# Right-hand buffers 96 bytes lower and the last stage's epsilon column behind its other buffers, in a hybrid encoder layer

## The chip, the cores and the metric

One NeuronCore of a Trainium2 chip. The metric is device time in microseconds of one execution of the whole program; the profile is of one execution, with TensorE (PE, its weight loads PEld), VectorE (DVE), ScalarE (ACT), GpSimd (POOL) and SyncE (SP).

## What is computed

One encoder layer on 512 tokens of width 1024 in float32. An RMS norm and an input projection feed three head groups (neighbourhood attention, a two-way gated recurrence, attention into 256 memory tokens), an output projection adds to x, and a second norm feeds PEER, a retrieval over 128 x 128 one-neuron experts; a last norm ends it. Cut to the part that fills most of the time:

```python
qp = (h @ w_query).reshape(B, T, PEER_HEADS, 2, PEER_QDIM // 2)
s = jnp.einsum('bthcd,hcnd->bthcn', qp, sub_keys)
top_s, top_i = lax.top_k(s, PEER_TOPK)          # per half, 16 of 128 keys
...                                              # 16 best of the 256 sums: eidx, gate
a = jax.nn.gelu(jnp.einsum('nd,ned->ne', xt, u[it]), approximate=False)
return jnp.einsum('ne,ned->nd', a * gt, v[it])  # 128 experts per token
```

## The kernel before

Five stages follow one another, each a function with its own block of engine programs: `build_mix` (projections, recurrence), `build_attention` (attentions, output projection, second norm), `build_routing` (query projection, top-k), `build_gates` (the chosen gates as a dense table) and `build_experts`.

Experts are worked in 128 tiles of 128 experts. u and v are read densely from memory in tiles of 512 KB. The last 256 tokens use every tile in full, with the gate table as a mask; for the first 256 tokens all activations are computed beforehand, and the chosen activations and v rows are gathered one token at a time.

Float32 operands that need precision are split into a float32r part and a float32r rest, so a product is three matmuls: hi x hi, lo x hi, hi x lo. ACT makes the hi part by a cast, DVE or POOL the rest by a subtraction. In `pe.matmul(out, a, b)`, a is the stationary operand, which a weight load of its own brings into the array, and b the moving one.

Lines that the prediction speaks of:
- L776, `project` in `build_mix`: input projections, stationary `w_hi` or `w_lo` (128 columns), moving `h_hi` or `h_lo` (512).
- L199, `first_acts`: activations of all 128 tiles for the first 256 tokens, during the end of attention, routing and gates. Stationary `h2hi` or `h2lo` (128 columns), moving `u_hi` or `u_lo` in four runs of 128 columns. The two pairs of u buffers are `u_hi`, `u_lo` and, under the names with `_early`, a second pair.
- L1569, in routing: stationary `wq_hi` or `wq_lo`, moving `h2hi` or `h2lo` (512).
- L1579 and L1746: scores in routing and one-hot products in gates, which stand between the blocks of L199.
- L2200 and L2201, `activations` in experts: for each of 8 slices k, stationary `u_hi` with moving `h2hi` (512 columns: rest and hi part of the last 256 tokens, put together at the stage's start), then stationary `u_lo` with moving `h2hi` (256).
- L2212, `outputs`: for four blocks, three matmuls with stationary `w_hi` or `w_lo` and moving `v_hi` or `v_lo` (512).
- L2234, `quad`: the gathered `rows` (moving, 512, float32) against `window` (stationary, 32 columns); 32 records in a round. L1224 is the output projection in attention, float32 as well.
- A round is four tiles; `over_rounds` runs 32. PE's order in a round is, four times, the next tile's activations and this tile's outputs, then two quads.
- ACT splits u at L2019 and v at L2024; DVE makes the rests at L2072 and L2077. SP loads u at L1935, v at L1924, gates at L1928, each after a wait that the slot is free.

SBUF is handed out as two stacks in each partition, one from the left (low addresses up), one from the right (high addresses down); each buffer is rounded up to 32 bytes. The right-hand stack begins at byte 229,344, which is 1791 x 128 + 96; it holds `x_sb`, `h2hi`, `h2lo` and `u_raw`, 16,384 bytes each. In `build_experts` the epsilon column `eps4` takes 32 bytes at 70,784 = 553 x 128, and all that is allocated after it lies 32 bytes past a multiple of 128.

Of the kernel before, what the change touches and what calls it, by code (L numbers as in the profile page):

```python
# [24 lines left out]
F32 = mybir.dt.float32  # L25
# [6 lines left out]
P = 128  # L32
# [175 lines left out]
def build_mix(nc, dram, keep, psum):  # L208
# [16 lines left out]
    with ExitStack() as ctx:  # L225
        def sb(name, shape, dt=F32):
            return ctx.enter_context(nc.sbuf_tensor(name, shape, dt))
# [28 lines left out]
        eps = sb("eps", [P, 1])  # L256
# [40 lines left out]
        def bank(n):  # L297
            return psum[:, n % BANKS, :]
# [5 lines left out]
        def await_emptied(eng, key):  # L304

            who, count = emptied[at[key]]
            eng.wait_ge(ev[who], count)
# [445 lines left out]
        def _(pe):  # L753
            wpos = [0]

            def weight_slots(k):

                slots = []
                for _ in range(k):
                    n = sorted(kv_job)[wpos[0]]  # L760
                    pe.wait_ge(s_w[n % WSLOTS], 16 * (n // WSLOTS + 1))
                    slots.append(n % WSLOTS)
                    wpos[0] += 1
                return slots

            def project(out, p):

                for second in range(2):
                    h = 2 * p + second
                    await_rest(pe, h)  # L770
                    for j in range(KD // 2):
                        k = second * (KD // 2) + j
                        if p == 0:
                            await_emptied(pe, ("hT", k, 0))
                        for a, b in ((w_hi, h_hi), (w_hi, h_lo), (w_lo, h_hi)):
                            last = pe.matmul(out, a[:, h % HALVES, j, :], b[:, k, :],  # L776
                                             start=(k == 0 and a is w_hi and b is h_hi), stop=(k == KD - 1 and a is w_lo))
                    if not second:
                        last.then_inc(s_half, 1)
                return last  # L780

            def run(n, key):
                kind, a, b = key
                out = bank(n)
                if kind == "mT":
                    if a == 0:
                        pe.wait_ge(s_xn, NT + MT)
                    for i in range(MT):
                        last = pe.transpose(out[:, i * P:(i + 1) * P], mem_sb[:, i, a * P:(a + 1) * P], ident[:])
                elif key in z_jobs:  # L790
                    last = project(out, z_jobs.index(key))
                elif kind == "mk":
                    for j, slot in enumerate(weight_slots(2)):
                        for k in range(KD):
                            last = pe.matmul(out[:, j * MEM:(j + 1) * MEM], wring[:, slot, k, :], mT[:, k, :],
                                             start=(k == 0), stop=(k == KD - 1))
                elif kind == "mv":
                    slots = weight_slots(2)
                    for m in range(MT):
                        for j, slot in enumerate(slots):  # L800
                            c = slice(m * MEM + j * P, m * MEM + (j + 1) * P)
                            for k in range(KD):
                                last = pe.matmul(out[:, c], mT[:, k, m * P:(m + 1) * P], wring[:, slot, k, :],
                                                 start=(k == 0), stop=(k == KD - 1))
                elif kind in ("navT", "iT"):
                    await_emptied(pe, ("nav" if kind == "navT" else "iz", a, 0))
                    for t in range(NT):
                        last = pe.transpose(out[:, t * P:(t + 1) * P], nvT[:, t * P:(t + 1) * P], ident[:])
                elif kind == "o":
                    hp = a  # L810
                    await_emptied(pe, ("x", 2 * hp + 1, NT - 1))
                    await_emptied(pe, ("lev", LEVELS, 2 * hp + 1))
                    for m in range(NT):
                        for s in range(2):
                            h = 2 * hp + s
                            last = pe.matmul(out[s * HD:(s + 1) * HD, :], v[:, m, h * HD:(h + 1) * HD],
                                             Am[:, s, m * T:(m + 1) * T], start=(m == 0), stop=(m == NT - 1))
                elif kind == "ms":
                    pe.wait_ge(s_osq, a + 1)
                    pe.wait_ge(s_late, 16 * len(late_consts))  # L820
                    last = pe.matmul(out, halves[:], osq[:, a, :], start=True, stop=True)
                return last

            def level_pair(n, lv, hp):

                if lv < LEVELS:
                    s = level_step(hp, lv)
                    pe.wait_ge(s_qk, 3 * (s + 1))
                    kt, qt = qk[:, s % RING, 1, :], qk[:, s % RING, 0, :]
                else:  # L830
                    pe.wait_ge(s_ksum, 1)
                    kt, qt = ksum[:, hp, :], q[:, hp, :]
                for t in range(NT):
                    c = slice(t * P, (t + 1) * P)
                    for side in range(2):
                        r = slice(HD * side, HD * side + HD)
                        last = pe.matmul(bank(n + side)[:, c], kt[r, c], qt[r, c], start=True, stop=True)
                        if t == NT - 1:
                            last.then_inc(pe_done, 1)

            def cross_pair(n, hp, m):

                if m == 0:
                    pe.wait_ge(s_ext, 6 * (hp + 1))
                others = [t for t in range(NT) if t != m]
                for t in others:
                    far = abs(t - m)
                    for side in range(2):
                        r = slice(HD * side, HD * side + HD)
                        kt = inter[r, hp, KF if t > m else KB, m * P:(m + 1) * P]  # L850
                        if far == 1:
                            qt = inter[r, hp, QF if t > m else QB, t * P:(t + 1) * P]
                        elif far == 2:
                            qt = ext[r, (t - 2) if t > m else (3 + t), :]
                        else:
                            qt = ext[r, 2 if t > m else 5, :]
                        last = pe.matmul(bank(n + side)[:, t * P:(t + 1) * P], kt, qt, start=True, stop=True)
                        if t == others[-1]:
                            last.then_inc(pe_done, 1)
# [8 lines left out]
            for n, job in enumerate(jobs):  # L868
                if job[0] == "hT":
                    continue  # L870
                if n >= BANKS:
                    who, count = emptied[n - BANKS]
                    pe.wait_ge(ev[who], count)
                second = (job[0] == "lev" and job[2] % 2) or (job[0] == "x" and job[1] % 2)
                if second:
                    if job[0] == "lev":
                        level_pair(n - 1, job[1], job[2] // 2)
                    else:
                        cross_pair(n - 1, job[1] // 2, job[2])
                    continue  # L880
                if job[0] in ("lev", "x"):
                    continue
                if job[:3] == ("mk", 0, 0):
                    await_emptied(pe, ("mT", KD - 1, 0))
                    await_emptied(pe, ("mT", KD - 2, 0))
                run(n, job[:3]).then_inc(pe_done, 1)


def build_attention(nc, dram, keep, psum):
# [928 lines left out]
def build_experts(nc, dram, keep, psum):  # L1818
# [18 lines left out]
    with ExitStack() as ctx:  # L1837
        def sb(name, shape, dt=F32):
            return ctx.enter_context(nc.sbuf_tensor(name, shape, dt))
# [6 lines left out]
        v_raw = sb("v_raw", [P, E, D])  # L1846
        v_hi = sb("v_hi", [P, 2, D], F32R)
        v_lo = sb("v_lo", [P, 2, D], F32R)
        eps = sb("eps4", [P, 1])
        g_in = sb("g_in", [P, 2, CH, 2, CHUNK])  # L1850
        wgt = sb("wgt", [P, 2, DENSE])
        pre = sb("pre", [P, 2, DENSE])
# [13 lines left out]
        std = sb("std4", [P, NT])  # L1866
        rstd = sb("rstd4", [P, NT])
        ss_half = sb("ss_half", [P, 2])
        part = sb("ss_part", [P, 1])

        s_u = [sem(f"u5_in{i}") for i in range(E)]
# [425 lines left out]
def build(nc, dram):  # L2297
    gates = nc.dram_tensor("gates", [T // CHUNK, NKEYS, NKEYS, CHUNK], F32).ap()
    acts = nc.dram_tensor("acts", [EARLY, NKEYS, T], F32).ap()
    with ExitStack() as ctx:  # L2300
# [26 lines left out]
        with ExitStack() as routed:  # L2327
            keep["chosen"] = sb(routed, "chosen", [P, 3, T])
            build_routing(nc, dram, keep, psum)
            build_gates(nc, dram, keep, psum)  # L2330
        build_experts(nc, dram, keep, psum)


# [32 lines left out]
```

## Time and profile before

| | us |
|---|---|
| median of 3 runs (1728.48 to 1731.12) | 1728.79 |
| span of the profiled execution | 1727.1 |
| PE busy in it | 1681.1 (97%) |
| DVE busy | 1132.2 (66%) |
| POOL busy | 857.4 (50%) |
| ACT busy | 763.1 (44%) |

Expert rounds run from about 880 us to the end, gates before that from 600, routing from 388. The page cuts the span into 40 slices: PE is at 9 tenths or more nearly everywhere from the second slice on, the granted clock at full level, and DMA at 9 tenths in 17 of the last 18 slices.

### The profile page before, as it was taken

What the parts mean: (1) busy time and instruction counts of PE and PEld (TensorE: products, weight loads), DVE (VectorE), ACT (ScalarE), POOL (GpSimd) and SP (SyncE); (2) the same over time, 40 slices, a digit from 0 to 9 for tenths busy, and PEclk for the clock granted to TensorE, in tenths of its full rate; (3) what the DMA queues carried; (4) which work ended last, traced back from release to release, by engine and by line L of the source; (5) the groups of instructions that cost most, each with busy time, mean ns of one, the idle gap of its engine ahead of it and who ended that gap; (6) DMA issues with size and microseconds to landing.
All of it is one profiled execution on the core that took longest, in us unless ns stands there. A gap on an engine that the chain in (4) does not pass through costs nothing. (4 is left out here: it accounts for less than half of the span.)

```text
span 1727.1 us, 27212 instructions
## 1 busy us (share of the span) xinstructions
PE 1681.1 (97%) x8912; PEld 1283.1 (74%) x8912; DVE 1132.2 (66%) x2449; ACT 763.1 (44%) x1199; POOL 857.4 (50%) x709
## 2 busy tenths in 40 slices
PE   6999999989999999999989999999999999999998
PEld 5877755567787878888877777777777777777775
DVE  3776765537887878888456566566565665665655
ACT  5454455444433345545444443444344444443443
POOL 2364240056878860000047656666566665565664
PEclk9999989999999999999999999999999999999999
DMA  4221260074444465777879999999999999999997
GB/s 177 100 92 62 50 196 1 17 253 147 164 166 146 159 217 162 253 267 267 292 256 367 338 352 340 329 359 331 328 361 328 339 356 333 334 354 329 338 352 274
DMA packets 210697, 426.72 MB, mean 247 GB/s; under 512 B 23232, under 2 KB 123712, under 8 KB 210496
## 3 DMA queue, kind: packets, MB, share of 16 engines
q1 hardware_dynamic: 159664, 272.87, 47.2%
q0 software_dynamic: 45056, 134.38, 20.3%
q10 hardware_dynamic: 5904, 18.56, 2.9%
q8 instruction: 38, 0.62, 0.2%
q14 instruction: 35, 0.29, 0.1%
HBM read 389.69 MB, written 36.04 MB: 247 GB/s over the span
## 5 line engine op out<-in xcount | busy, mean ns | idle before, releaser
L2200 PE MATMUL psum<-h2hi,u_hi 128*128 128x512 f32 x1016 | 365.4, 398 | 0.0
L2001 POOL DMA_INDIRECT rows<-in_peer_v,row_i x248 | 244.9, 988 | 213.4 <-PE psum L2234 147.5
L1976 POOL DMA_INDIRECT spot<-acts_first,spot_i x256 | 276.6, 1080 | 83.9 <-issue 79.0
L2201 PE MATMUL psum<-h2hi,u_lo 128*128 128x256 f32 x1024 | 287.3, 281 | 0.0
L2200 PEld LDWEIGHTS psum<-h2hi,u_hi 128*128 128x128 f32 x1016 | 190.7, 188 | 69.5 <-issue 24.3
L2029 ACT ACTIVATE gel<-pre 128x256 f32<-128x256 f32 x128 | 53.4, 417 | 404.5 <-DVE pre L2082 404.5
L2072 DVE TENSOR_TENSOR u_lo<-u_raw,u_hi 128x1024 fp32r<-128x1024 f32 x126 | 154.5, 1227 | 77.2 <-ACT u_hi L2019 76.6
L2212 PE MATMUL psum<-v_hi,w_hi 128*128 128x512 f32 x512 | 202.7, 396 | 2.4 <-DVE w_lo L2095 2.4
L2212 PE MATMUL psum<-v_hi,w_lo 128*128 128x512 f32 x512 | 202.7, 396 | 0.0
L2212 PE MATMUL psum<-v_lo,w_hi 128*128 128x512 f32 x512 | 202.6, 396 | 0.0
L2201 PEld LDWEIGHTS psum<-h2hi,u_lo 128*128 128x128 f32 x1024 | 194.0, 189 | 4.4
L2077 DVE TENSOR_TENSOR v_lo<-v_raw,v_hi 128x1024 fp32r<-128x1024 f32 x128 | 155.8, 1217 | 2.8 <-ACT v_hi L2024 2.8
L2082 DVE TENSOR_REDUCE pre<-psum 128x256 f32<-128x512 f32 x128 | 88.5, 691 | 96.4 <-PE psum L2201 94.7
L1447 POOL TENSOR_TENSOR u_lo<-u_raw,u_hi 128x1024 fp32r<-128x1024 f32 x32 | 79.1, 2482 | 126.6 <-ACT u_hi L1391 126.6
L2024 ACT CAST v_hi<-v_raw 128x1024 fp32r<-128x1024 f32 x128 | 133.5, 1043 | 3.9 <-DMA v_raw<-in_peer_v 3.1
L2019 ACT CAST u_hi<-u_raw 128x1024 fp32r<-128x1024 f32 x126 | 131.6, 1044 | 0.0
L1965 POOL MEMSET coef<- 128x4096 f32 x1 | 3.5, 3517 | 242.8 <-POOLq L1611 242.8
L2212 PEld LDWEIGHTS psum<-v_hi,w_hi 128*128 128x128 f32 x512 | 96.1, 188 | 26.1 <-DVE w_lo L2095 2.9
L2212 PEld LDWEIGHTS psum<-v_hi,w_lo 128*128 128x128 f32 x512 | 96.2, 188 | 23.2
L2234 PE MATMUL psum<-rows,window 128*32 128x512 f32 x992 | 112.9, 595 | 0.0
L199 PE MATMUL psum<-u_hi_early,h2hi 128*128 128x512 f32 x264 | 108.3, 410 | 2.7 <-POOL u_lo_early L1447 2.0
L2212 PEld LDWEIGHTS psum<-v_lo,w_hi 128*128 128x128 f32 x512 | 96.2, 188 | 17.4
(271 smaller groups left out, 3438.8 us busy)
## 6 DMA issues: line engine op xcount, KB each, us to landing
u_raw<-in_peer_u SPq DMA_DIRECT2D x256, 512.0 KB, 5.4
v_raw<-in_peer_v SPq DMA_DIRECT2D x128, 512.0 KB, 7.2
acts_first<-gel SPq DMA_DIRECT2D x64, 256.0 KB, 2.6
gates<-chunk ACTq DMA_DIRECT2D x32, 512.0 KB, 5.8
g_in<-gates SPq DMA_DIRECT2D x64, 256.0 KB, 8.3
wring<-in_w_in SPq DMA_DIRECT2D x24, 512.0 KB, 3.5
wq_raw<-in_w_query SPq DMA_DIRECT2D x16, 512.0 KB, 5.0
w_out<-in_w_out SPq DMA_DIRECT2D x1, 4096.0 KB, 14.1
```

The source lines that it names most:

```text
L199: last = pe.matmul(out, a[:, k, c], b[:, :, j], start=(k == 0 and i == 0), stop=(k == KD - 1 and i == 2))
L1976: pool.indirect_dma_start(spot[:, t:t + 1], None, spots, bass.IndirectOffsetOnAxis(ap=spot_i[:, t:t + 1], axis=0)).then_inc(s_spot, 16)
L2001: pool.indirect_dma_start(rows[:, slot, :], None, values, bass.IndirectOffsetOnAxis(ap=row_i[:, t:t + 1], axis=0)).then_inc(s_rows[q % PER ...
L2019: act.copy(u_hi[:, s % 2, :, :], u_raw[:, s, :, :]).then_inc(s_uhi, 1)
L2024: act.copy(v_hi[:, s % 2, :], v_raw[:, s, :]).then_inc(s_vhi, 1)
L2072: dve.tensor_tensor(u_lo[:, s % 2, :, :], u_raw[:, s, :, :], u_hi[:, s % 2, :, :].bitcast(F32), ALU.subtract).then_inc(s_ulo, 1)
L2077: dve.tensor_tensor(v_lo[:, s % 2, :], v_raw[:, s, :], v_hi[:, s % 2, :].bitcast(F32), ALU.subtract).then_inc(s_vlo, 1)
L2082: dve.tensor_reduce(pre[:, s % 2, :], psum[:, ACTS + s % 2, :].rearrange("p (a t) -> p t a", a=2), AX.X, ALU.add).then_inc(s_pre, 1)
L2200: pe.matmul(bank, u_hi[:, s % 2, k, :], h2hi[:, k, :], start=(k == 0), stop=False)
L2201: last = pe.matmul(bank[:, 0:DENSE], u_lo[:, s % 2, k, :], h2hi[:, k, GATHERED:T], start=False, stop=(k == KD - 1))
L2212: last = pe.matmul(psum[:, m, :], a[:, s % 2, t], b[:, s % 2, c], start=(kind == "first" and e == 0 and a is w_hi and b is v_hi), stop=(ki ...
L2234: last = pe.matmul(psum[j * COLS:(j + 1) * COLS, SUMS + half, :], window[:, z, j, :], row_of(kind, z, j)[:, c], start=(kind == "open" and ...
```

## The change

A buffer of 24 float32 a partition, `top_pad`, which nothing reads or writes, is allocated from the right at the end of `build_mix`, ahead of the other right-hand buffers and for the rest of the program; the allocation of `eps4` moves behind that of `ss_half`.

```diff
@@ build_mix, at its end
                 run(n, job[:3]).then_inc(pe_done, 1)
+    nc.alloc_sbuf_tensor("top_pad", [P, 24], F32, side="right")
@@ build_experts
         v_lo = sb("v_lo", [P, 2, D], F32R)
-        eps = sb("eps4", [P, 1])
         g_in = sb("g_in", [P, 2, CH, 2, CHUNK])
...
         ss_half = sb("ss_half", [P, 2])
+        eps = sb("eps4", [P, 1])
         part = sb("ss_part", [P, 1])
```

First byte in the partition, and its remainder by 128 before and after, worked out from sizes and order. Every slice that a matmul takes of these buffers begins at a multiple of 512 bytes (of `window`, 128) from the buffer's first byte, so each operand has its buffer's remainder.

| buffer | role in matmuls | byte before | before | after |
|---|---|---|---|---|
| h_hi, h_lo | moving, L776 | 94,848; 111,232 | 0 | 0 |
| w_hi1, w_lo1 (L776's w_hi, w_lo) | stationary, L776 | 135,808; 141,952 | 0 | 0 |
| u_hi, u_lo, both pairs | moving L199, stationary L2200, L2201 | 17,536; 25,728; 44,160; 52,352 | 0 | 0 |
| wq_hi, wq_lo | stationary, L1569 | 72,832; 81,024 | 0 | 0 |
| h2hi, h2lo | stationary L199, moving L1569, L2200, L2201 | 196,576; 180,192 | 96 | 0 |
| v_hi, v_lo | moving, L2212 | 54,400; 62,592 | 0 | 0 |
| w_hi, w_lo of experts | stationary, L2212 | 79,008; 81,056 | 32 | 0 |
| rows, window | moving, stationary, L2234 | 108,704; 107,680 | 32 | 0 |
| mixT, w_out | stationary, moving, L1224 | 74,368; 130,688 | 0 | 0 |
| hot_j, hot_i | stationary, moving, L1746 | 60,544; 68,736 | 0 | 0 |
| x_sb, u_raw | none but the last quads | 212,960; 163,808 | 96 | 0 |

The other buffers of `build_experts` behind `eps4` go from 32 to 0 likewise. In attention the left-hand stack ends at 163,648, and the lowest right-hand buffer comes to 163,712.

## Rows read from the trace of the kernel before

**Rows 1.** The page's busy us (share of the span) and instructions of each engine
```profile
PE 1681.1 (97%) x8912; PEld 1283.1 (74%) x8912; DVE 1132.2 (66%) x2449; ACT 763.1 (44%) x1199; POOL 857.4 (50%) x709
```

**Rows 2.** Windows: us, busy PE, PEld, DVE, ACT, POOL, granted clock, DMA share, GB/s
```profile
388.00:600.00 212.00, 211.66 (x954) 169.66 (x953) 176.52 (x744) 81.76 (x106) 161.62 (x68) 1.00 0.48 156
600.00:880.00 280.00, 273.12 (x1441) 231.34 (x1440) 207.69 (x430) 137.01 (x183) 37.20 (x15) 0.99 0.72 239
880.00:1700.00 820.00, 817.61 (x4478) 616.76 (x4478) 508.20 (x730) 345.99 (x505) 522.43 (x506) 1.00 0.94 340
```

**Rows 3.** The only wait of PE after 880 us: total us, times, longest
```profile
PE psum L2212 <- DVE w_lo L2095: 2.4, 1, 2.4
```

**Rows 4.** Chain that ended last: start us, length us, what and how many
```profile
929.59 3.57 PE psum L2234 x32
...
967.96 2.80 PE psum L2212 x12
...
1689.20 3.57 PE psum L2234 x32
```

**Rows 5.** Timeline of PE in projection: start us, us, line, operands, shape
```profile
48.11 0.39 PE L776 MATMUL psum<-h_hi,w_hi 128*128 128x512 f32 x1
...
56.95 0.39 PE L776 MATMUL psum<-h_hi,w_hi 128*128 128x512 f32 x1
```

**Rows 6.** Timeline of PE in routing and gates, three series
```profile
462.87 0.39 PE L1569 MATMUL psum<-h2hi,wq_hi 128*128 128x512 f32 x1
...
465.90 0.39 PE L1569 MATMUL psum<-h2lo,wq_hi 128*128 128x512 f32 x1
...
503.73 0.40 PE L199 MATMUL psum<-u_hi,h2lo 128*128 128x512 f32 x1
...
506.07 0.39 PE L199 MATMUL psum<-u_lo,h2hi 128*128 128x512 f32 x1
...
703.75 1.05 PE L1746 MATMUL psum<-hot_i,hot_j 128*128 128x128 f32 x8
```

**Rows 7.** Timeline of PE in an expert round: eight pairs, then outputs
```profile
1002.40 0.40 PE L2200 MATMUL psum<-h2hi,u_hi 128*128 128x512 f32 x1
...
1005.21 0.40 PE L2212 MATMUL psum<-v_hi,w_hi 128*128 128x512 f32 x1
```

**Rows 8.** Windows view, columns as in rows 2, of two series
```profile
48.00:57.00 9.00, 9.00 (x42) 7.44 (x41) 8.70 (x2) 3.09 (x6) 4.86 (x4) 1.00 0.50 168
463.00:466.00 3.00, 3.00 (x15) 2.41 (x14) 3.00 (x10) 0.00 (x0) 3.00 (x2) 1.00 0.00 0
```

**Rows 9.** Groups by line and shape: count, busy us, mean ns, idle before
```profile
L2234 PE MATMUL psum<-rows,window 128*32 128x512 f32 x992 | 112.9, 595 | 0.0
L199 PE MATMUL psum<-u_lo_early,h2hi 128*128 128x512 f32 x264 | 104.6, 396 | 0.0
L199 PE MATMUL psum<-u_lo,h2hi 128*128 128x512 f32 x248 | 98.9, 399 | 0.0
L1746 PE MATMUL psum<-hot_i,hot_j 128*128 128x128 f32 x512 | 64.9, 275 | 0.0
L1224 PE MATMUL psum<-w_out,mixT 128*128 128x512 f32 x96 | 44.3, 604 | 0.0
...
L2212 PEld LDWEIGHTS psum<-v_hi,w_hi 128*128 128x128 f32 x512 | 96.1, 188 | 26.1 <-DVE w_lo L2095 2.9
```

**Rows 10.** Timeline of PE in projection after other work
```profile
132.65 0.39 PE L776 MATMUL psum<-h_lo,w_hi 128*128 128x512 f32 x1
...
133.57 0.39 PE L776 MATMUL psum<-h_hi,w_lo 128*128 128x512 f32 x1
133.81 0.39 PE L776 MATMUL psum<-h_hi,w_hi 128*128 128x512 f32 x1
```

**Rows 11.** Groups of ACT, columns as in rows 9
```profile
L2024 ACT CAST v_hi<-v_raw 128x1024 fp32r<-128x1024 f32 x128 | 133.5, 1043 | 3.9 <-DMA v_raw<-in_peer_v 3.1
L2019 ACT CAST u_hi<-u_raw 128x1024 fp32r<-128x1024 f32 x126 | 131.6, 1044 | 0.0
```

## The prediction

> **What bounds the kernel now.** I read the page's busy times first, then the stages, the waits, the chain that ended last, and the matmuls' start times. PE is busy 97% of 1727.1 us [rows 1]; the median of the runs, 1728.79 us, is 1.7 us above the profiled span, and I keep that difference. By stages [rows 2], PE is idle 0.3 us of 212 in routing, 7 of 280 through gates and early activations, 2.4 of 820 in the expert rounds, at the full granted clock (1.00, 0.99, 1.00, the 2.4 GHz level). A busy PE is not yet a PE at its peak, because matmuls overlap in the records, so two more views are needed. The waits of PE are few: nothing in the expert rounds makes it wait but 2.4 us once [rows 3]. And the chain of the rounds is PE alone: the blocks of 32 window matmuls start at 929.59 and, 29 rounds later, at 1689.20 [rows 4], which is 26.19 us a round with no drift. So the time is set by how soon one matmul may start after another, and a change in that interval goes straight into the span.
>
> **What the interval is, and where it differs.** The interval is read from start times (first and last row of an unbroken series, divided by the steps between them). All four series that follow are 512-column float32r matmuls at granted clock 1.00.
> - Projection L776: both operands (h_hi or h_lo, and w_hi or w_lo) begin at multiples of 128. 48.11 to 56.95 over 39 steps [rows 5]: 226.7 ns.
> - Query projection L1569: only the moving operand (h2hi, h2lo) is off, by 96. 462.87 to 465.90 over 13 steps [rows 6]: 233.1 ns.
> - Early activations L199: only the stationary operand (h2hi, h2lo) is off, by 96. 503.73 to 506.07 over 10 steps [rows 6]: 234.0 ns.
> - Experts' outputs L2212: only the stationary operand (w_hi, w_lo) is off, by 32. Twelve take 2.80 us [rows 4]: 233.3 ns.
> The experts' activations have the moving operand off by 96: a pair of 512 and 256 columns takes (1005.21 - 1002.40)/8 = 351 ns [rows 7].
> Neither transfers nor other engines explain the split: the aligned series ran with DMA at 0.50, DVE 97% and POOL 54% busy, that of L1569 with DMA at 0.00 and DVE and POOL at 100% [rows 8].
>
> **The change part by part.** It adds no instruction, wait or transfer, and moves none; what it changes is the remainder by 128 of every operand named in the table of the change. All prices are thus differences of intervals.
> 1. *Experts' outputs, L2212.* 512 x 3 matmuls (the count of one kind of its weight loads in [rows 9], three kinds). Aligned, I take 226.7 [rows 5]: 233.3 - 226.7 = 6.6 ns x 1536 = 10.1 us.
> 2. *Experts' activations, L2200 and L2201.* 1024 pairs. The 512 takes 226.7; no aligned 256-column float32r series exists in the trace, so it is bounded: from above by what it takes now, 351 - 233 = 118 ns; from below by a 128-column matmul with its weight load, (1.05 us - 0.275)/7 = 111 ns for the eight of L1746 [rows 6, 9]. I take half of 226.7, 113.4, since the row it is nearest to is the same moving stream twice as long. Pair 340.1, saving 10.9 x 1024 = 11.2 us (6.3 at the upper bound, 13.6 at the lower).
> 3. *Early activations, L199.* 264 x 3 + 248 x 3 = 1536 (one row of three for each pair of u buffers, [rows 9]): (234.0 - 226.7) x 1536 = 11.2 us.
> 4. *Query projection, L1569.* By the loops 16 x 8 x 3 = 384, x 6.4 ns = 2.5 us.
> 5. *Start-up after an interruption.* Where L776 resumes after other work, its first steps are not at 226.7 though both operands are aligned: 132.65 to 133.81 is five steps at 232 [rows 10], 27 ns too many in all. L199 is interrupted some 80 times (by the loops: 48 blocks of one-hot products, 16 of query projection, 16 of scores), the experts 32 times: 112 x 27 ns = 3.0 us taken back (none to twice that).
> 6. *Window matmuls, L2234.* rows and window come from 32 to 0, but they are float32 and not float32r; the other float32 group of 512 columns, L1224, has aligned operands and 604 ns against 595 [rows 9]. Nothing.
> 7. *Other engines and transfers.* ACT's split of u_raw (off by 96) takes 1044 ns, of v_raw (aligned) 1043; both run beside PE: nothing [rows 11]. DVE's rests and the transfers into u_raw and v_raw I take alike: nothing, and an end of either sign hides behind PE, as PE waits for neither [rows 3]. Epsilon is written and read as before: nothing.
> What covers the gain: with 0.6 us less a round, the same bytes need 26.19/25.53 x 0.94 = 0.96 of the DMA engines, still short of full. Buffers come free earlier by the same amount, so SP's waits shrink with the round. POOL in routing goes from 162 of 212 us, 76%, to some 78%, still behind PE [rows 2].
> Sum: 10.1 + 11.2 + 11.2 + 2.5 - 3.0 = 32.0 us. From the profile's own time, 1727.1 - 32.0 = 1695.1; with the 1.7 around it, **1696.8**. With the bounds of the 256 columns (2.4 more, 4.9 less) and of the start-up (3.0 either way), and up to 3 us lost where transfers at 0.96 come late, an estimate from the one wait of 2.4 us [rows 3], this case reaches from 1691 to 1708.
>
> **The rivals.**
> *One operand alone counts.* The weight load lasts 188 ns [rows 9] and lies inside the 227 of the matmul before it, so its address could be free, and only steps 2 and 4 pay: 13.7 us, 1715 (8.8 us and 1720 with 256 columns at 118). Against it: L2212 and L199 have an aligned moving operand and still take 233. If instead the moving operand were free, steps 1 and 3 pay 21.3 us less start-up: 1710. The case: 1708 to 1720. The Trainium skill ("TensorE: Matmul & The Clock Gate", step-by-step part on what each phase is for) says that the array has two independent read ports and that loading weights takes no bandwidth from the running matmul; by it the stationary operand's address would not matter and 1715 would come out. L2212's 233.3 ns [rows 4] speaks against that rule.
> *The remainder by 128 is not the cause.* What sets L776 apart may be something else that its buffers share, and then nothing moves: 1728.8, from 1725.4 to 1732.2. For it: in each series all matmuls share one remainder, so the four series are only four observations; and L776's own steps at 0.23 to 0.24 us after a pause [rows 10] show that aligned operands don't guarantee 226.7. The Trainium skill ("SBUF — State Buffer", Specifications) gives SBUF lines of 16 bytes; 32 and 96 are multiples of 16, so by that rule the old addresses cross no more lines than the new, and the time would stay. No row fits a cost by lines of 16 bytes; the four series fit one by 128. That the pad misses its place, or that the buffers don't fit, belongs here too; the table shows that it should not be so.
> *Slower: both operands in step collide.* Now the moving read and the weight read beside it have different remainders in these lines; afterwards both begin at a multiple of 128, in each of some 5,500 matmuls. If the steps then stay at the widest that aligned L776 shows after a pause, 0.24 us (133.57 to 133.81) [rows 10], instead of settling, L2212 and the 512s of L2200 lose 6.7 ns x 2552, L199 6.0 x 1536, L1569 6.9 x 384: 29 us, 1758. It decides from the point where the mean interval stays above 233; halfway there it is 1743. Against it: L776 stays at 226.7 over the 39 steps of [rows 5].
>
> **How the numbers follow.** Both operands count, as summed: 0.58, 1697. One operand alone: 0.22, 1708 to 1720. Not the cause: 0.15. Collision: 0.05. The predicted time is the first case's, 1697. The range takes in the first two, 1691 to 1720, which leaves out 0.20. Within 0.2% (3.5 us, about what a measurement of this kernel can tell from no change) is 0.15, slower by more 0.05, faster by more 0.80.
>
> **What would show it.** In the profile after: L2212's twelve in 2.72 us (2.80 now); a pair of the experts' activations at 340 ns (351); L199 and L1569 at 227 to 229; a round of 25.5 us; the window blocks of L2234 unchanged at 3.57. If the twelve stay at 2.80 but the pairs shorten, the stationary operand is free. If PE's intervals shorten but the round doesn't, PE waits have appeared, at DVE's w_lo or at a landing. It is wrong if the 512s stay at 233: then 128 is not the measure.

## The result, and the profile after

| | before | after |
|---|---|---|
| median of 4 runs, us | 1729.60 | 1719.44 |
| range of the runs | 1728.48 to 1731.12 | 1716.89 to 1722.31 |
| ratio, 95% interval | | 0.994 (0.9928 to 0.9953) |
| span of the profiled execution | 1727.1 | 1720.2 |
| a second profile of the changed kernel | | 1715.7 |

Faster by 10 us, with the sign that was forecast and a third of the size: 32.0 us were summed, 10.2 came. The time lies just inside the upper end of the range, 1720, but not within 1691 to 1708, which the first case was given; the upper end came from the rival "one operand alone", which the series below rule out.

The page after, the line that answers to [rows 1]:

```profile
PE 1667.2 (97%) x8912; PEld 1281.3 (74%) x8912; DVE 1130.5 (66%) x2449; ACT 763.7 (44%) x1199; POOL 856.6 (50%) x709
```

PE is as busy a share as before, so the bound has not changed. All lines behind `build_mix` count one higher (L2212 is L2213 now). The chain that ended last, to be laid beside [rows 4] (start us, length us, what, how many):

```profile
889.06 2.78 PE psum L2213 x12
...
925.40 3.57 PE psum L2235 x32
...
1682.50 3.57 PE psum L2235 x32
```

The window blocks are 29 rounds apart, (1682.50 - 925.40)/29 = 26.107 us against 26.193. The rounds gave 0.086 us each, 2.8 us in 32, where 20 were summed. The window blocks themselves stay at 3.57, as expected. The timeline of PE inside one tile shows why (start us, us, line, operands; first and later starts of a tile's eight pairs and twelve outputs):

```profile
1012.89 0.39 PE L2201 MATMUL psum<-h2hi,u_hi 128*128 128x512 f32 x1
...
1015.70 0.40 PE L2213 MATMUL psum<-v_hi,w_hi 128*128 128x512 f32 x1
...
1017.34 0.39 PE L2213 MATMUL psum<-v_lo,w_hi 128*128 128x512 f32 x1
...
1018.48 0.39 PE L2201 MATMUL psum<-h2hi,u_hi 128*128 128x512 f32 x1
```

The eight pairs take 1015.70 - 1012.89 = 2.81 us, 351 ns each, what they took before [rows 7]. The outputs begin slowly, 1015.70 to 1017.34 is seven steps of 234 ns, and only the last five are at 228. The query projection, in contrast, does what was forecast:

```profile
462.06 0.39 PE L1570 MATMUL psum<-h2hi,wq_hi 128*128 128x512 f32 x1
...
467.28 0.39 PE L1570 MATMUL psum<-h2hi,wq_lo 128*128 128x512 f32 x1
```

23 steps of 227 ns, against 233 in [rows 6]. The stretch of early activations, routing and gates is read from the first start of L199 to the first start of the experts. Before:

```profile
334.51 0.47 PE L199 MATMUL psum<-u_hi_early,h2hi 128*128 128x512 f32 x1
...
877.48 1.19 PE L2195 MATMUL psum<-h2hi,u_hi 128*128 128x256 f32 x8 [3.38 <-PEq L1611]
```

After, in the second profile:

```profile
333.76 0.47 PE L199 MATMUL psum<-u_hi_early,h2hi 128*128 128x512 f32 x1
...
868.92 2.05 PE L2196 MATMUL psum<-h2hi,u_hi 128*128 128x256 f32 x8 [3.38 <-PEq L1612]
```

542.97 us became 535.16: 7.8 us of the gain are here (6.8 in the first profile, 536.20). So of the 11.4 us between the two spans 1727.1 and 1715.7, 7.8 lie here, 2.8 in the rounds and 0.8 ahead of L199. In the first profile of the changed kernel L199 began at 337.09, 2.6 us late. In the second it began at 333.76, and in the profiles of the kernel before and of five variants at 332.8 to 335.0, with the change or without it, so this was chance.

### The profile page after: what moved, and what is told of

It is laid out like the page before. It is cut to its first block and busy times, and to the rows that moved or that the text cites. A ratio compares the mean times of both kernels' runs of the same rounds, so it can differ in the third digit from the quotient of the medians.

```text
span 1720.2 us, 27212 instructions
## 1 busy us (share of the span) xinstructions
PE 1667.2 (97%) x8912; PEld 1281.3 (74%) x8912; DVE 1130.5 (66%) x2449; ACT 763.7 (44%) x1199; POOL 856.6 (50%) x709
## 5 line engine op out<-in xcount | busy, mean ns | idle before, releaser
L2201 PE MATMUL psum<-h2hi,u_hi 128*128 128x512 f32 x1016 | 366.4, 401 | 0.0
L2201 PEld LDWEIGHTS psum<-h2hi,u_hi 128*128 128x128 f32 x1016 | 191.0, 188 | 69.8 <-issue 24.3
L2213 PE MATMUL psum<-v_hi,w_hi 128*128 128x512 f32 x512 | 203.0, 396 | 2.6 <-DVE w_lo L2096 2.6
L2213 PE MATMUL psum<-v_hi,w_lo 128*128 128x512 f32 x512 | 200.9, 392 | 0.0
L2213 PE MATMUL psum<-v_lo,w_hi 128*128 128x512 f32 x512 | 199.9, 390 | 0.0
L2213 PEld LDWEIGHTS psum<-v_hi,w_hi 128*128 128x128 f32 x512 | 96.1, 188 | 24.8 <-DVE w_lo L2096 3.1
L2213 PEld LDWEIGHTS psum<-v_hi,w_lo 128*128 128x128 f32 x512 | 96.1, 188 | 23.5
L199 PE MATMUL psum<-u_hi,h2hi 128*128 128x512 f32 x248 | 102.0, 411 | 7.5 <-PEq L1288 3.5
L199 PE MATMUL psum<-u_hi_early,h2hi 128*128 128x512 f32 x264 | 106.7, 404 | 2.5 <-POOL u_lo_early L1448 2.0
```

Of the source, the lines that this page charges most:

```text
L199: last = pe.matmul(out, a[:, k, c], b[:, :, j], start=(k == 0 and i == 0), stop=(k == KD - 1 and i == 2))
L2201: pe.matmul(bank, u_hi[:, s % 2, k, :], h2hi[:, k, :], start=(k == 0), stop=False)
L2213: last = pe.matmul(psum[:, m, :], a[:, s % 2, t], b[:, s % 2, c], start=(kind == "first" and e == 0 and a is w_hi and b is v_hi), stop=(ki ...
```

## The experiments

Two theories stood at the start. A, settling: a uniform series of 512s with both remainders 0 settles at 226.7 ns after some steps, and each change of width or interruption starts it anew. B, traffic: the reads of the expert rounds are disturbed by the DMA share of 0.95 there. The rounds of all kernels are read from the same two rows of the chain, the first and the last window block, 29 rounds apart. Ratios are against runs of the kernel before that were taken beside the variant (median 1729.95 us, for the last ratio 1730.24).

### Series with nothing else at work

The edit replaces the whole layer. `mov` and `stat` are one moving and one stationary buffer at remainder 0; offsets are in float32, so 8 is 32 bytes and 24 is 96. Four small matmuls stand between series.

```python
for i in range(48):                       # one series: offsets o (moving), p (stationary)
    pe.matmul(psum[:, i % 6, 0:n], stat[:, p + i % 8 * 128:][:, :128], mov[:, o + i % 8 * 512:][:, :n], ...)
```

> This kernel leaves the whole layer out: it loads x, rounds it into one moving and one stationary buffer, and runs series of matmuls with nothing else on the chip at work; each series has its own remainders by 128. Theory A (settling): with both remainders 0 a uniform series of 512 columns settles at 226.7 ns a step after some ten steps, one with a remainder of 32, 64 or 96 in either operand stays at 231 to 238, and pairs of 512 and 256 columns do not settle whatever the remainder: 351 to 354 ns a pair at 0/0 and at 96/0. Eight 512s grouped ahead of eight 256s do better than pairs: under 2.75 us for the sixteen, against 2.82 in pairs. Rival B (traffic): what kept the expert rounds from 227 and 340 is the DMA share of 0.95 there, so with nothing else at work the pairs at 0/0 take 340 ns and twelve outputs behind them 2.72 us.

Timeline of PE in this kernel, one merged row for each series of 48: start, length, line, width. In order: 512 columns at 0/0 (moving/stationary), 96/0, 0/32, 0/96, 96/96, 64/0, 0/64, then 256 columns at 0/0.

```profile
29.76 11.18 PE L67 MATMUL psum<-mov,stat 128*128 128x512 f32 x48
41.95 11.46 PE L72 MATMUL psum<-mov,stat 128*128 128x512 f32 x48
54.43 11.46 PE L77 MATMUL psum<-mov,stat 128*128 128x512 f32 x48
66.91 11.50 PE L82 MATMUL psum<-mov,stat 128*128 128x512 f32 x48
79.42 11.17 PE L87 MATMUL psum<-mov,stat 128*128 128x512 f32 x48
91.61 11.26 PE L92 MATMUL psum<-mov,stat 128*128 128x512 f32 x48
103.89 11.46 PE L97 MATMUL psum<-mov,stat 128*128 128x512 f32 x48
...
153.84 6.01 PE L117 MATMUL psum<-mov,stat 128*128 128x256 f32 x48
```

Either operand alone off costs about 0.28 us in 48, 6 ns a matmul, as the rows of before had it. But 96/96 is as quick as 0/0: it is not the multiple of 128 that counts here, but that both operands have the same remainder. Neither theory had said so. And 64/0 costs a third of the others, 229 ns a step against A's expectation of 231 or more, while 0/64 costs as much as they do. The 256s take 120 ns a step at 0/0 ((6.01 - 0.28)/47 = 122 with the slow first step), not the 113.4 of the prediction.

The pairs in the same kernel, second and last pair of 24, first at 0/0 and then with the moving operand at 96:

```profile
184.57 0.39 PE L137 MATMUL psum<-mov,stat 128*128 128x512 f32 x1
...
192.34 0.40 PE L137 MATMUL psum<-mov,stat 128*128 128x512 f32 x1
...
194.32 0.39 PE L143 MATMUL psum<-mov,stat 128*128 128x512 f32 x1
...
202.02 0.39 PE L143 MATMUL psum<-mov,stat 128*128 128x512 f32 x1
```

22 pairs in 7.77 us, 353 ns, at 0/0; in 7.70 us, 350 ns, at 96/0. Aligning the pairs makes them no faster with no transfer and no other engine at work. Whole tiles at 0/0 take 2.81 us for the eight pairs and 2.78 for the twelve outputs here, as in the changed kernel with its transfers: theory B falls. By the start times of the pairs at 0/0 it is 237 ns on average from a 512 to its 256 and 117 from there to the next 512. So it is the 512 that misses its settled time by most.

One tile with the eight 512s ahead of the eight 256s, from its start to its outputs:

```profile
275.77 1.98 PE L180 MATMUL psum<-mov,stat 128*128 128x512 f32 x8
...
278.54 2.91 PE L184 MATMUL psum<-mov,stat 128*128 128x512 f32 x12
```

Grouped by width, the sixteen took 2.77 us against 2.81 in pairs: better, short of the 2.75 expected.

### Each half of the change alone

```diff
+    nc.alloc_sbuf_tensor("top_pad", [P, 24], F32, side="right")    # pad alone
```

> Only the 96 bytes on the right; w_hi, w_lo, rows and window stay at 32. Theory A: L199 and L1569 gain what they gain with the whole change (some 9 us, less what waits take back), the pairs of the rounds do not gain and the outputs stay at 2.80 us: 1720 to 1723 against 1729.6. The steps as predicted would give 1729.6 - 21.9 = 1708.

1719.92 us, ratio 0.9945 (0.9929 to 0.9962). Chain of the pad alone:

```profile
919.62 3.57 PE psum L2235 x32
...
1678.26 3.57 PE psum L2235 x32
```

A round of 26.160: 0.033 less than before, 1.1 us in 32, where step 2 had 11.2. That is what theory A had for the rounds, and the time is just under its 1720. Of the 11 us between the two profiled spans (1716.0 here) 8.2 lie in the stretch of L199 and 1.7 ahead of it.

```diff
-        eps = sb("eps4", [P, 1])          # behind v_lo; now behind ss_half: epsilon alone
+        eps = sb("eps4", [P, 1])
```

> Only the epsilon column moved; h2hi and h2lo stay at 96. Theory A: the outputs' twelve start from pairs that are not in step and gain at most what they gain with the whole change, some 0.02 us of 2.80 each: 1726 to 1730 against 1729.6. The step as predicted would give 1719.5.

1723.19 us, ratio 0.9966 (0.9952 to 0.998). Its stretch of L199 is unchanged, 877.85 - 334.88 = 542.97 us, as expected:

```profile
334.88 0.47 PE L199 MATMUL psum<-u_hi_early,h2hi 128*128 128x512 f32 x1
...
877.85 1.38 PE L2195 MATMUL psum<-h2hi,u_hi 128*128 128x256 f32 x8 [3.38 <-PEq L1611]
```

Its chain:

```profile
895.20 2.76 PE psum L2212 x12
...
931.36 3.57 PE psum L2234 x32
...
1685.36 3.57 PE psum L2234 x32
```

A round of 26.000: 0.193 less than before, 6.2 us in 32, and more than the whole change gives. The expectation was wrong here: the outputs follow pairs whose moving operand is still at 96, and from those they settle sooner (2.76 us for twelve) than from the pairs at 0/0 (2.78 above). The profiled span fell by 4.0 us only: at the stage's start 1.4 us went into seven steps of 427 ns at a granted clock of 0.50, the 1.2 GHz level, soon after a wait of 2.5 us for `w_lo`; the other profiles have that wait and no such steps. The parts don't add: in the rounds epsilon alone gives 6.2 us, the pad alone 1.1, both 2.8.

### The eight 512s ahead of the eight 256s

```diff
                 for k in range(KD):
                     ...
                         pe.matmul(bank, u_hi[:, s % 2, k, :], h2hi[:, k, :], start=(k == 0), stop=False)
+                for k in range(KD):
                     last = pe.matmul(bank[:, 0:DENSE], u_lo[:, s % 2, k, :], h2hi[:, k, GATHERED:T], ...)
```

On the changed kernel:

> The changed kernel, and in each tile's activations the eight 512-column matmuls run ahead of the eight of 256 columns. Theory A: the 512s settle at 227, and the round falls by at least 0.2 us from 26.1: 1710 to 1714. Rival B (traffic): the order makes no difference, 1719.

1712.11 us, ratio 0.9897 (0.9881 to 0.9914). Chain:

```profile
921.66 3.57 PE psum L2236 x32
...
1671.21 3.57 PE psum L2236 x32
```

A round of 25.847. On the kernel before:

> The kernel before with the eight 512s ahead of the eight 256s, remainders as before. Theory A: without settled 512s the order alone gains little: a round of 26.1 to 26.2 us, 1727 to 1730. Rival D (order alone): the grouping is worth its 0.26 us a round whatever the remainders, 1721.

1731.55 us, ratio 1.0006 (0.9996 to 1.0016). Chain:

```profile
930.71 3.57 PE psum L2235 x32
...
1692.07 3.57 PE psum L2235 x32
```

A round of 26.254, 0.06 worse than before, and the time no better: rival D falls, and A's small gain did not come either. So neither the remainders (0.086 a round) nor the order (-0.06) do much alone; together they give 0.346 a round, 11 us in 32. In the grouped order the remainders are worth 26.254 - 25.847 = 0.407 a round, 13 us, two thirds of what the prediction had summed for the rounds. Twelve outputs and the next tile's eight 512s form one uniform series of twenty there. This version beats both kernels.

### Same remainder, or remainder zero

> The layer left out as in the first series kernel; more series. Theory A2 (relative remainder): what decides is the difference of the two operands' remainders, so 512s at 32/32, 64/64 and 16/16 settle at 226.7 as at 0/0, and 32/96 does not (231 or more). Rival C (absolute): only 0/0 and 96/96 settle. Pairs: moving 0 with both stationaries 0 takes 353 ns a pair, with other remainders 346 to 351; 256s in a row at 0/0 take 120, at other remainders 115 to 120. In tiles of eight pairs and twelve outputs at 0, pairs at another remainder save up to 7 ns x 8.

Same kind of kernel. Series of 24: 512 columns at 32/32, 64/64, 16/16 and 32/96; then 256 columns at 0/32 and 0/64.

```profile
30.15 5.73 PE L67 MATMUL psum<-mov,stat 128*128 128x512 f32 x24
36.90 5.73 PE L72 MATMUL psum<-mov,stat 128*128 128x512 f32 x24
43.65 5.79 PE L77 MATMUL psum<-mov,stat 128*128 128x512 f32 x24
50.45 5.86 PE L82 MATMUL psum<-mov,stat 128*128 128x512 f32 x24
...
64.08 3.10 PE L92 MATMUL psum<-mov,stat 128*128 128x256 f32 x24
68.20 3.00 PE L97 MATMUL psum<-mov,stat 128*128 128x256 f32 x24
```

32/32 and 64/64 are as quick as each other, 32/96 is slow: among multiples of 32 it counts that the two are equal, not that they are 0, so rival C falls. A2 holds in part only. 16/16 is equal too and lies between (230 ns), and the difference alone does not set the price: 64/0 and 0/64 are the same 64 apart by 128 and took 229 and 233. For 256 columns an unequal pair is quick: at 0/64 a step settles at 113, half of 226.7 and under the 115 to 120 expected.

The pairs in this kernel took 347 to 353 ns with the moving operand at 0 and the stationary ones at other remainders, a little outside what was expected, and 353 or 354 with all three at 32, 64 or 96, as at 0/0. None came near 340. One pace is not settled by the remainders: pairs with all at 64 took 347 ns in the first series kernel and 353 here. In tiles with the outputs at 0, other remainders of the pairs brought a tile from 5.59 us (first series kernel) to as little as 5.53, somewhat more than was expected; this was not tried in the whole kernel.

The same in the kernel, by the epsilon column ahead of `v_raw`, so that v_hi, v_lo, w_hi and w_lo all stand at 32:

```diff
+        eps = sb("eps4", [P, 1])
         v_raw = sb("v_raw", [P, E, D])
         ...
-        eps = sb("eps4", [P, 1])          # behind ss_half
```

> The changed kernel with the epsilon column ahead of v_raw, so that in the experts' outputs both operands are at remainder 32; h2hi at 0. Theory A2 (difference of the remainders): the outputs settle as with both at 0, and the round is 26.11 us as in the changed kernel. Rival C (the remainder itself): the round is 26.16 or more, as with the pad alone.

1716.83 us in one run. Chain:

```profile
884.63 2.75 PE psum L2213 x12
...
920.86 3.57 PE psum L2235 x32
...
1676.98 3.57 PE psum L2235 x32
```

A round of 26.073, no worse than with both at 0 (26.107), where the pad alone has 26.160; why it is even shorter stays open. With all outputs at remainder 32 the twelve take 2.75 us. In the kernel too it counts that the two are equal: two multiples of 128 are one case of that.

### Runs of L199's length

> The layer left out again; runs of 4, 8, 12, 24 and 48 matmuls of 512 columns, each run closed by four float32 matmuls of 128 columns, as the one-hot products close the runs of L199; moving at 0, stationary at 0 or at 96. Theory A: at 0/0 a run starts with five to nine steps of 228 to 236 and then takes 226.7, so the saving per matmul against 0/96 grows with the run: under 2 ns in runs of 4, 3 to 5 in runs of 12 (L199), 7 in runs of 48. Rival E (constant price): a misaligned matmul costs its 7 ns whatever the run's length.

Series kernel, runs closed by four float32 matmuls of 128 columns. One run each of 4, 12 and 48, stationary at 0 and then at 96:

```profile
37.49 1.17 PE L68 MATMUL psum<-mov,stat 128*128 128x512 f32 x4
...
50.22 1.18 PE L74 MATMUL psum<-mov,stat 128*128 128x512 f32 x4
...
94.09 2.98 PE L92 MATMUL psum<-mov,stat 128*128 128x512 f32 x12
...
108.73 3.05 PE L98 MATMUL psum<-mov,stat 128*128 128x512 f32 x12
...
154.68 11.14 PE L116 MATMUL psum<-mov,stat 128*128 128x512 f32 x48
...
178.25 11.48 PE L122 MATMUL psum<-mov,stat 128*128 128x512 f32 x48
```

The saving per matmul is 2.5 ns in runs of 4 by these rounded rows, 6 in runs of 12, 7 in runs of 48. It grows with the run as A has it, and in runs of 4 and 12 it is a little more than expected. A constant price is ruled out at the short end only. With the moving operand in four runs of 128 columns, as L199 has it, the twelve took 2.98 and 3.05 us as well.

### The changed kernel once more

> The changed kernel once more, for its profile: a round of 26.11 us again; the first early activation starts between 332 and 335 us if the late landing of w_out in its first profile was chance, at 337 if the change causes it.

1717.82 us; rounds of 26.107 again and L199 from 333.76, as quoted above. What PE waited for POOL between 200 and 880 us, in this second profile:

```profile
PE psum L199 <- POOL u_lo_early L1448: 3.5, 8, 1.5
...
PE psum L199 <- POOL u_lo L1448: 1.4, 8, 0.2
```

In the first profile of the changed kernel:

```profile
PE psum L199 <- POOL u_lo_early L1448: 2.0, 7, 1.0
...
PE psum L199 <- POOL u_lo L1448: 1.4, 8, 0.2
```

Before:

```profile
PE psum L199 <- POOL u_lo_early L1447: 2.0, 2, 1.5
```

PE waited for `w_out` in both profiles of the changed kernel (2.8 and 2.5 us), so its late landing is not what set the late start of L199 in the first one.

## Why the prediction was right and wrong

**What bounds the kernel** was right: PE's chain sets the end, and each change of the step showed in the round at once. No wait of PE took the rounds' gain; the steps themselves hardly shortened. That the time lies inside the range is luck: the case that was summed missed it by 11 us, and the rival whose bound lets it in is wrong.

**That the remainders cost 6 to 7 ns a matmul in a uniform series** was right, in both operands: 11.46 and 11.46 against 11.18 us in 48. With that the rival "one operand alone" falls: a stationary operand at 32 or 96 (11.46 and 11.50) slows the steps with nothing else at work. The Trainium skill ("TensorE: Matmul & The Clock Gate", step-by-step part) says that loading weights takes no read bandwidth from the running matmul; what was drawn from it, that the stationary operand's address would not matter, does not agree with these rows. The lines of 16 bytes that the Trainium skill gives ("SBUF — State Buffer", Specifications) don't explain the runs either: by them 0/32 would have cost nothing. What the prediction had wrong was the form: not "multiple of 128", but "both alike" (96/96 and 32/32 as quick as 0/0). In its four series one operand stood at 0 each time, so it could not see the difference.

**Step 2, the pairs, failed, and by most**: 11.2 us forecast, nothing measured. Its term took 226.7 from a uniform series and half of that for the 256s, and added them. In alternation neither holds: 353 ns a pair at 0/0 in quiet (237 for the 512, 117 for the 256), 350 at 96/0, 351 in the kernel before and after, where 340 was forecast. The bounds given for the 256s (111 to 118) didn't help, since the 512 in a pair was taken as certain; and 256s in a row at 0/0 took 120, above the upper bound. What should have warned is [rows 10]: aligned 512s after something else are not yet at 226.7, and in a pair every 512 comes after something else.

**Step 1, the outputs, was mis-sized through step 5.** 10.1 us were forecast. Step 5 counted a start-up for each of the 32 rounds; it comes in each of the 128 tiles, because the outputs follow the pairs, and costs more than the 27 ns assumed: in the tile shown, the first seven steps have (234 - 226.7) x 7 = 51 ns. Twelve took 2.78 us, not 2.72. With only epsilon moved they took 2.76, and the round gave 6.2 us.

**Steps 3 and 4, L199 and the query projection, were right in kind and a third too large.** 11.2 + 2.5 less 80 x 27 ns, 11.5 us, were forecast for their stretch; 7.8 and 6.8 came, and none with epsilon alone. By the start times in the second profile, the 1453 steps from one L199 matmul to the next, pauses (over 260 ns) left out, fell from 233.4 to 227.6 ns on average, 8.4 us; the 368 of the query projection fell from 233.2 to 226.8, 2.3 us. The pauses between L199's matmuls grew by 2.4 us, and by 2.7 in the first profile. The waits for POOL's rests are a part of that: 4.9 us against 2.0 before, 3.4 in the first profile. The line "POOL ... still behind PE" was wrong, by averaging POOL over the stretch, where single rests now come last. What else lengthened the pauses in the first profile stays open.

**Step 6** came true, window blocks at 3.57 before and after, but not for its reason: `rows` and `window` stood together at 32 before and at 0 after, equal both times, so the blocks say nothing of float32. **The idle neighbours** were right: no new wait in the rounds.

**The rival "not the cause"** was right in one sentence and wrong as a whole: that aligned operands don't guarantee 226.7 is what cost the gain. **The collision** was worth its 0.05 as a forecast of the time; the pairs at 0/0, 3 ns slower than at 96/0, are its only trace, and a doubtful one, since pairs with all at 64 took 347 or 353.

## What to carry to other kernels

A step measured in a uniform stream may be charged only where the stream is uniform: look at what stands before and behind each matmul, and count start-ups by changes of width and not by pauses. Two edits can be worth little alone and much together: the remainders gave 0.086 us a round, the grouping by width -0.06, both 0.346. In series of 512-column float32r matmuls, give the moving and the stationary operand the same remainder (0, 32, 64 and 96 were tried), and group matmuls of one width; a small kernel of bare series shows in one run what each combination takes.

## What the runs showed of the hardware that was not expected

- float32r, 512 columns, both operands at the same remainder (0, 32, 64 or 96): 226.7 ns a step once settled, at the 2.4 GHz level. Different remainders, of those tried: 229 (64/0) to 235.
- Settling took up to ten steps after other work, and its length depends on what came before: after pairs at 96/0 the outputs take 2.76 us, after pairs at 0/0 2.78.
- 256 columns: 120 ns a step at 0/0, 113 at 0/64, so that the best remainder depends on the width.
- 512s and 256s in turn: 347 to 354 ns a pair over all the remainders tried, never the 340 of the settled 512 and half of it.

What in the reads makes a stream settle, why 16/16 settles only in part, why 64/0 costs less than 0/64 and why pairs at 64/64 have two paces, no run here shows; that stays open. Whether float32 matmuls mind the remainders is open too: the window blocks had equal ones in every run.
